# Gate and up products of a feed-forward network as seven block products per pair instead of eight

**Profile.** One profiled execution on the slowest core, in us unless ns is written; L12 is line 12 of the kernel. 1 busy time (PEld: TensorE's weight loads), 2 busy tenths in 40 slices (PEclk: granted clock), 3 DMA queues, 4 the chain that ended last, 5 costly groups with the idle time before them and its releaser, 6 DMA issues.

```text
span 2760.3 us, 35655 instructions
## 1 busy us (share of the span) xinstructions
PE 2667.5 (97%) x14914; PEld 2288.7 (83%) x14914; DVE 1239.2 (45%) x1728; ACT 954.3 (35%) x1441; POOL 657.1 (24%) x406
## 2 busy tenths in 40 slices
PE   7999999999988999999999999999999998999998
PEld 4888888888877888888888888888887787888887
DVE  5334433445497443443332533533225586533333
ACT  5232223323376233322231423223213375422232
POOL 2222222313177112232211122321011266000001
PEclk9999999999999999999999999999999999999999
DMA  6334333314430223433331233433212520233232
GB/s 232 100 109 143 115 107 107 124 52 135 118 73 1 75 94 107 133 122 104 107 118 51 71 114 123 129 100 99 70 61 86 157 62 16 85 92 106 84 103 81
DMA packets 77488, 273.75 MB, mean 99 GB/s; under 512 B 9488, under 2 KB 12816, under 8 KB 76304
## 3 DMA queue, kind: packets, MB, share of 16 engines
q1 hardware_dynamic: 77328, 271.48, 31.7%
HBM read 258.34 MB, written 13.11 MB: 98 GB/s over the span
## 4 chain that ended last, share of the span: by engine, by line
PE 87%; DVE 7%; ACT 2%; issue 2%; DMA 1%; POOL 0%; SPq 0%; DVEq 0%; ACTq 0%; POOLq 0%
PE ring L1427 74%; PE ring L1436 7%; DVE ptl L986 1%; DVE neg_max L963 1%; PE bank L1366 1%; PE row L1351 1%; DMA h<-x_t 1%; DVE wlo L1004 1%; ACT pth L788 1%; PE ring L1386 1%; DVE prob L976 1%; ACT whi L645 1%; DVE rstd L996 1%; DVE xl L1102 0%; PE ring L1334 0%
## 5 line engine op out<-in xcount | busy, mean ns | idle before, releaser
L1427 PE MATMUL ring<-xh,whi 128*128 128x512 f32 (+1 forms) x2712 | 752.5, 346 | 12.0 <-DVE wlo L1004 7.0
L1427 PE MATMUL ring<-xh,wlo 128*128 128x512 f32 (+1 forms) x2712 | 750.2, 345 | 0.0
L1427 PE MATMUL ring<-xl,whi 128*128 128x512 f32 (+1 forms) x2712 | 750.1, 345 | 0.0
L1004 DVE TENSOR_TENSOR wlo<-raw,whi 128x1024 fp32r<-128x1024 f32 (+1 forms) x280 | 391.4, 1398 | 522.3 <-ACT whi L645 521.7
L492 POOL TENSOR_TENSOR ada_tile<-ada_tile,cond_row 128x1024 f32<-128x1024 f32 x130 | 311.6, 2397 | 1062.0 <-DVE ada_prod L1011 1062.0
L1427 PEld LDWEIGHTS ring<-xh,whi 128*128 128x128 f32 x2712 | 468.0, 188 | 81.0 <-issue 8.7
L1427 PEld LDWEIGHTS ring<-xh,wlo 128*128 128x128 f32 x2712 | 469.3, 188 | 67.4
L1427 PEld LDWEIGHTS ring<-xl,whi 128*128 128x128 f32 x2712 | 469.5, 188 | 67.0
L645 ACT ACTIVATE whi<-raw 128x1024 fp32r<-128x1024 f32 (+1 forms) x280 | 314.4, 1123 | 99.3 <-PE ring L1427 84.9
L1427 PE MATMUL ring<-ah,wlo 128*128 128x512 f32 (+1 forms) x1078 | 298.8, 346 | 0.0
L1427 PE MATMUL ring<-al,whi 128*128 128x512 f32 (+1 forms) x1078 | 298.1, 346 | 0.0
(11 more groups left out here) (170 smaller groups left out, 2760.8 us busy)
## 6 DMA issues: line engine op xcount, KB each, us to landing
raw<-w_gu SPq DMA_DIRECT2D x176, 512.0 KB, 3.7
ada_tile<-w_turned SPq DMA_DIRECT2D x130, 512.0 KB, 3.7
raw<-w_down SPq DMA_DIRECT2D x64, 704.0 KB, 4.0
raw<-w_in SPq DMA_DIRECT2D x24, 512.0 KB, 3.7
raw<-w_out SPq DMA_DIRECT2D x16, 512.0 KB, 4.5
ada_first<-w_first SPq DMA_DIRECT2D x4, 1536.0 KB, 15.9
k<-qk_parts SPq DMA_DIRECT2D x16, 384.0 KB, 7.0
q<-qk_parts SPq DMA_DIRECT2D x8, 576.0 KB, 10.1
```

What stands on the lines that cost most here:

```text
L1004: dve.tensor_tensor(wlo[:, slot, 0:nk * P], raw[:, slot, 0:nk * P], whi[:, slot, 0:nk * P].bitcast(F32), ALU.subtract).then_inc(wlo_ready, 1)
L1427: last = pe.matmul(out[:, a:b], w, x[:, k, a:b], start=(i == 0 and m == 0), stop=(i == nk - 1 and m == 2))
```

**Starting point.**

| what | value |
|---|---|
| time, median of 3 runs | 2764.34 us (2761.88 to 2765.91) |
| the profiled execution: time, span | 2762.08 us, 2760.3 us |
| TensorE busy | 2667.5 us (97%) |
| VectorE, ScalarE, GpSimd busy | 1239.2, 954.3, 657.1 us (45, 35, 24%) |
| chain that ended last: TensorE's share | 87%, of it 74% in the line of the plain products |
| GpSimd's modulation product, 1024 columns | 2.397 us |
| ScalarE's rounding of a weight tile (1024 columns, some 1408) | 1.123 us |
| ScalarE's rounding of an activation (768 columns, some 512) | 0.793 us |

**Reference program.**

```python
def swiglu(x, w_gate, w_up, w_down):
    return (jax.nn.silu(x @ w_gate) * (x @ w_up)) @ w_down
...
    h = h + 0.5 * g1 * swiglu(modulate(rms_norm(h, p['g_ffn1']), s1, sc1), p['w1_gate'], p['w1_up'], p['w1_down'])
    hc = hc + 0.5 * g1c * swiglu(modulate(rms_norm(hc, p['g_ffn1']), s1c, sc1c), p['w1_gate'], p['w1_up'], p['w1_down'])
...
    h = h + 0.5 * g3 * swiglu(modulate(rms_norm(h, p['g_ffn2']), s3, sc3), p['w2_gate'], p['w2_up'], p['w2_down'])
```

**Patch.** In 20 of the 22 pairs of a stage, the 2 x 2 block product [gate; up] (128 features each) by two halves of the input features, with even and odd 128-token blocks as the columns, is worked out in Winograd's form of Strassen's scheme: seven block products of 4 feature blocks by half of the tokens, instead of eight. GpSimd forms four sums of weight blocks per pair and, once per stage, the four turned blocks of x; the sums are split into rounded part and rest like everything else. ScalarE copies three partial results from PSUM, VectorE adds them to others, and the last accumulate in PSUM. The first two pairs of a stage stay as they were. There are five groups (5, 4, 4, 4 and 5 pairs) instead of two. Weights are loaded and split in pieces of 512 columns, with 7 raw and 5 split buffers. The modulation takes one tile per pair or down product; its column sums write their unused product into PSUM.

```diff
-GROUPS = 2
-GF = NF // GROUPS
+BOUNDS = (0, 5, 9, 13, 17, 22)
+GROUPS = len(BOUNDS) - 1
+ROOM = 5
+PLAIN = 2
 W_IN_TILES, W_OUT_TILES = 12, 8
-FFN_TILES = 2 * NF + GROUPS * KD
+PIECE = 4 * P
+WHOLE_TILE = ((0, 4), (4, 8))
+PIECES, RAWS, AHEAD = 5, 7, 4
...
+                        a11, a21, a22, a12 = [raw("gu", w, i, u, half) for u, half in ((0, 0), (1, 0), (1, 1), (0, 1))]
+                        piece(a11)
+                        piece(None, sums=4 * mixed + 1)
+                        piece(None, sums=4 * mixed + 2)
+                        piece(a12)
+                        piece(a21, sums=4 * mixed + 3, frees=(a21,))
+                        piece(a11, sums=4 * mixed + 4, frees=(a11, a12))
+                        piece(a22, frees=(a22,))
+                        mixed += 1
...
-        raw = sb("raw", [P, 2, GF * P])
-        whi = sb("whi", [P, 2, GF * P], F32R)
-        wlo = sb("wlo", [P, 2, GF * P], F32R)
+        raw = sb("raw", [P, RAWS, PIECE])
+        whi = sb("whi", [P, PIECES, PIECE], F32R)
+        wlo = sb("wlo", [P, PIECES, PIECE], F32R)
...
+        th = sb("th", [P, 3, HALF, half], F32R, work)
+        tl = sb("tl", [P, 3, HALF, half], F32R, work + 18432)
+        sq = sb("sq", [P, 2, TOK], F32, work)
+        act_hi = sb("act_hi", [P, ROOM, TOK], F32R, work + 36864)
+        act_lo = sb("act_lo", [P, ROOM, TOK], F32R, work + 52224)
...
+        ada_junk = side
...
+        def pair_banks(i, w2):
+            return ring[pair_ring(i)][:, 0:w2], ring[0][:, 512:512 + w2], ring[1][:, 512:512 + w2]
...
+                pool.tensor_tensor(s_one[:], raw[:, a21 % RAWS], raw[:, a22 % RAWS], ALU.add).then_inc(s_done, 1)
...
+                pool.tensor_tensor(s_two[:], s_one[:], raw[:, a11 % RAWS], ALU.subtract).then_inc(s_done, 1)
+                pool.tensor_tensor(raw[:, a21 % RAWS], raw[:, a11 % RAWS], raw[:, a21 % RAWS], ALU.subtract).then_inc(s_done, 1)
...
+                pool.tensor_tensor(raw[:, a11 % RAWS], raw[:, a12 % RAWS], s_two[:], ALU.subtract).then_inc(s_done, 1)
...
+            def turned_sums():
+                base, done = X_STEPS * n, 4 * t_before(n)
+                parts = t_parts(s)
+                for p, (t1, c, a, b) in enumerate(parts):
+                    pool.wait_ge(x_ready, base + (KD * (p + 1) if len(parts) == 2 else X_STEPS))
+                    v = t1.rearrange("p k (b e q) -> p (k b) e q", e=2, q=P)
+                    nb = (b - a) // P // 2 * HALF
+                    e0, o0, e4, o4 = v[:, 0:nb, 0], v[:, 0:nb, 1], v[:, nb:2 * nb, 0], v[:, nb:2 * nb, 1]
+                    for x, (out, in0, in1) in enumerate(((e0, o0, e0), (o0, o4, o0), (o4, o4, e0), (e4, e4, o4))):
+                        if x in (2, 3):
+                            pool.wait_ge(traw_done, done + 4 * p + x)
+                        pool.tensor_tensor(out, in0, in1, ALU.subtract).then_inc(traw_done, 1)
...
+            for unit in s["units"][PLAIN:]:
+                if len(unit) == 2:
+                    g, d = unit
+                    if (g, d) == (GROUPS - 1, 0):
+                        act.preload_act_table(ACT.Sqrt)
+                    ada_next((n, *unit))
+                    for e in range(len(plan.parts(g))):
+                        ahead(s["down"][unit] + e)
+                    if open_pair is not None:
+                        round_product(open_pair)
+                        open_pair = None
+                    ada_slot((n, *unit))
+                    if g == GROUPS - 1:
+                        square_after(s, (GROUPS - 1) * KD, n, d, s["out_width"])
+                    continue
+                i = unit[0]
...
+                a_bank, b_bank, c_bank = pair_banks(i, w2)
+                ahead(q)
+                if open_pair is not None:
+                    round_product(open_pair)
+                open_pair = i
+                if i == PLAIN:
+                    round_turned(3)
+                act.wait_ge(piece_used, q + 1)
+                if k > 0:
+                    act.wait_ge(comb_done, 3 * k)
+                act.activation(m1[:, 0:w2], a_bank, ACT.Copy).then_inc(copy_done, 1)
+                ahead(q + 1)
+                act.wait_ge(piece_used, q + 2)
+                act.activation(m5[:, 0:w2], c_bank, ACT.Copy).then_inc(copy_done, 1)
+                ahead(q + 2)
+                act.wait_ge(piece_used, q + 3)
+                act.activation(u2[:, 0:w2], a_bank, ACT.Copy).then_inc(copy_done, 1)
+                ada_next((n, *unit))
+                ahead(q + 3)
+                if i == PLAIN and n in plan.first_ada:
+                    make_rows((0, 2, 3).index(n) + 2)
+                ahead(q + 4)
+                ada_slot((n, *unit))
+                ahead(q + 5)
+                act.wait_ge(comb_done, 3 * k + 3)
+                act.activation(c1[:, 0:width], c1[:, 0:width], ACT.Silu).then_inc(silu_done, 1)
+                ahead(q + 6)
...
+            def product_odd(i):
+                k = s["mixed"] + i - PLAIN
+                dve.wait_ge(silu_done, p0 + i + 1)
+                dve.wait_ge(comb_done, 3 * k + 2)
+                dve.tensor_tensor(c1_odd, c1_odd, in_blocks(c22[:, 0:w2]), ALU.mult)
+            def product_rest(i):
+                dve.wait_ge(silu_done, p0 + i + 1)
+                if i < PLAIN:
+                    dve.wait_ge(piece_used, s["pair"][i] + 4)
+                    dve.tensor_tensor(c1[:, 0:width], c1[:, 0:width], ring[1][:, 0:width], ALU.mult).then_inc(prod_done, 1)
+                else:
+                    dve.wait_ge(piece_used, s["pair"][i] + 7)
+                    dve.tensor_tensor(c1_even, c1_even, in_blocks(pair_banks(i, w2)[0]), ALU.mult).then_inc(prod_done, 1)
...
+                a_bank, b_bank, c_bank = pair_banks(i, w2)
+                if open_pair is not None:
+                    product_rest(open_pair)
+                ahead(q)
+                if open_pair is not None:
+                    rest_product(open_pair)
+                open_pair = i
+                if i == PLAIN:
+                    rest_turned(3)
+                ahead(q + 1)
+                ahead(q + 2)
+                ada_slot((n, *unit))
+                ahead(q + 3)
+                dve.wait_ge(piece_used, q + 4)
+                dve.wait_ge(copy_done, 3 * k + 1)
+                dve.wait_ge(alo_done, p0 + i)
+                dve.tensor_tensor(c1_even, in_blocks(b_bank), in_blocks(m1[:, 0:w2]), ALU.add).then_inc(comb_done, 1)
+                ahead(q + 4)
+                dve.wait_ge(piece_used, q + 5)
+                dve.wait_ge(copy_done, 3 * k + 2)
+                dve.tensor_tensor(c22[:, 0:w2], a_bank, m5[:, 0:w2], ALU.add).then_inc(comb_done, 1)
+                ahead(q + 5)
+                dve.wait_ge(piece_used, q + 6)
+                dve.wait_ge(copy_done, 3 * k + 3)
+                dve.tensor_tensor(c1_odd, in_blocks(c_bank), in_blocks(u2[:, 0:w2]), ALU.add).then_inc(comb_done, 1)
+                ahead(q + 6)
+                product_odd(i)
...
+            def block_product(bank, q, moving, start):
+                pe.wait_ge(wlo_ready, q + 1)
+                out = bank.rearrange("p (b q) -> p b q", q=P)
+                for k in range(HALF):
+                    w_h, w_l = (w[:, q % PIECES, k * P:(k + 1) * P] for w in (whi, wlo))
+                    x_h, x_l = moving(k)
+                    for m, (w, x) in enumerate(((w_h, x_h), (w_h, x_l), (w_l, x_h))):
+                        last = pe.matmul(out, w, x, start=(start and k == 0 and m == 0), stop=(k == HALF - 1 and m == 2),
+                                         skip_group_check=not start)
+                last.then_inc(piece_used, 1)
+            def x_block(k0, odd):
+                return lambda k: (of_x(xh, k0 + k, odd), of_x(xl, k0 + k, odd))
+            def t_block(x):
+                return lambda k: (of_t(th, x, k), of_t(tl, x, k))
+            def seven_products(i):
+                k, q = s["mixed"] + i - PLAIN, s["pair"][i]
+                g = max(g for g in range(GROUPS) if BOUNDS[g] <= i)
+                place = i - max(PLAIN, BOUNDS[g])
+                a_bank, b_bank, c_bank = pair_banks(i, w2)
+                if i == PLAIN:
+                    pe.wait_ge(silu_done, p0 + PLAIN)
+                elif g > 0 and place < 2:
+                    pe.wait_ge(resid_done, s["resid"] + KD * g - 1 + place)
+                else:
+                    pe.wait_ge(prod_done, p0 + i - 1)
+                block_product(a_bank, q, x_block(0, 0), True)
+                if i == PLAIN:
+                    pe.wait_ge(prod_done, p0 + PLAIN)
+                    pe.wait_ge(tlo_done, done + turned)
+                if place > 0:
+                    pe.wait_ge(comb_done, 3 * k)
+                block_product(c_bank, q + 1, t_block(0), True)
+                if i == PLAIN:
+                    pe.wait_ge(tlo_done, done + 2 * turned)
+                pe.wait_ge(copy_done, 3 * k + 1)
+                block_product(a_bank, q + 2, t_block(1), False)
```

(135 more changed lines are left out.)

649 lines of the change are left out of this document (383 added, 266 removed).

**After the run.** The edit cost 6.2% of the run time.

The change makes the kernel slower: 2935.6 us (median of 4 runs, 2932.77 to 2938.32) against 2763.88 us, a ratio of 1.0621 (95% interval 1.0603 to 1.0640). That is 171.7 us more, where 120 us less were forecast: 291.6 us are missing.

The account below looks back on a forecast made before the run. TensorE was taken to bound the stages that the change touches, so time follows what it streams: 2764 us less 141 gross gain plus 21 of waits gives 2644 us, range 2620 to 2685.

Parts of the forecast that it names:

- Block products of 384 columns take 0.1735 us, and a pair falls from 16.66 to 14.57 us: TensorE, gate and up pairs over 768 tokens: 2.09 us saved per pair, 125 us over 60 pairs.
- a forecast of 10.08: Last stage, 512 tokens: a pair falls from 10.90 to 10.08 us on TensorE, 16 us over 20 pairs.
- the gross gain of 141 us: TensorE, pairs of all stages: total saving forecast from fewer streamed columns, before any waits are added back.
- VectorE's 9.5 us and GpSimd's 7.2 us per pair fit into 14.6, and run ahead of TensorE, so little shows: Pairs: splits, combinations, column sum on VectorE, and sums and product on GpSimd, fit beside TensorE with little delay showing.
- A wait of about 1.3 us at each group of five, eight times, 11 us: Groups of five pairs: ScalarE splits a second down piece before rounding the last activation, delaying the fifth block; 11 us.
- 3.2 and 2.1 us against 4.2: Groups of five: buffer free after 3.2 us, then 0.4 + 0.8 + 0.9 us, too late for the fifth block at 4.2.
- 10 us for all dependent boundaries and the turned blocks: Waiting at the seven dependent boundaries and for the turned blocks of x at each stage's third pair: 10 us.
- The start of a stage: Each stage's third pair: waiting for the turned blocks of x, counted within the 10 us shared with the dependent boundaries.
- The strongest way to the other side: Pairs: in-order ScalarE and VectorE reach PSUM copies and combinations late; 2.5 us each, 200 us over 80; slower 0.04.

**Why the prediction was wrong.**

The main cause of the slowdown is an order of work, not an amount: it stands for 132 of the 291.6 us between forecast and measurement. At down products, ScalarE takes the modulation's column sum before it splits the next weights, so its split waits for GpSimd's product, that for VectorE's column sum, that for VectorE's split, and that for ScalarE's split before. One turn takes 6.67 us. Before the change a down product over 11 feature blocks lasted 11.6 us (93.1 us for eight, in which TensorE was never idle), and the same chain hid behind it. In five groups one over four blocks needs 4.35 us, and the chain sets the pace: eight took 46.8 us beside modulation and 34.8 us beside little of it. With only that sum moved behind the split the kernel took 2803.2 us, 132 less than 2935.6 and still 39 more than before the change; with the order kept and GpSimd's product at down products cut to an eighth of its columns it took 2776.3 us, 159 less. The second cause is GpSimd's new sums, which hold up VectorE: with most of them left out the kernel took 2832.1 us, 103.6 less. That run takes GpSimd's own time away too, but ScalarE waited for the weight sums for 9.4 us only in the whole kernel. Both causes are seen through the clock too, which falls behind long gaps and makes each cost more.

Point by point:

- *Block products of 384 columns take 0.1735 us, and a pair falls from 16.66 to 14.57 us.* Right. Undisturbed pairs took 14.7 us (73.5 us for five), and 10.05 us in the last stage (40.2 for four, in the run in which ScalarE's two orders were changed and GpSimd's sums cut) against a forecast of 10.08. At these rates TensorE had the gross gain of 141 us to give.
- *VectorE's 9.5 us and GpSimd's 7.2 us per pair fit into 14.6, and run ahead of TensorE, so little shows.* This is the step that failed. A sum of durations per engine says that work fits; it says nothing of when it comes. The sum was too small as well: in pairs with modulation VectorE was busy for 13.4 us a pair (53.7 us in 70 us, four pairs) and not 9.5, for its splits took 1.2 us there on average and not 0.70; GpSimd's 7.7 us (30.9 in four) were near the forecast. And it was made for the pairs alone; the down products, whose length the change cut from 11.6 to 4.35 us, were looked at only for a late rounding in the groups of five. At the down products of a group of four, ScalarE was busy for 12.7 us in a stretch of 47 us that ran at the chain's pace.
- *A wait of about 1.3 us at each group of five, eight times, 11 us.* Nearly right: the eight waits for the activation's rest are 1.25 us six times and 1.1 us in the last stage, 9.7 us, though the terms given for it (3.2 and 2.1 us against 4.2) come to 1.1. The groups of four have such a wait too, 0.36 us, and 0.96 us in the last stage; all 20 come to 15.9 us.
- *10 us for all dependent boundaries and the turned blocks.* Too small, for two reasons. ScalarE rounds the last pair's activation before it copies the first partial result: with the copy first alone the kernel took 2900.9 us, 34.7 less. And VectorE's subtractions stretch beside GpSimd's operations: a split of 512 columns, priced at 0.70 us, took 0.69 alone but 0.98 on average. With the weight sums and the turning of x cut to a fraction and nothing else touched, the kernel took 2832.1 us, 103.6 less.
- *The start of a stage,* in the same 10 us. It lost 59 us in four stages. The first two pairs, whose own products the change left alone, took 46.1 to 46.8 us in the three stages over 768 tokens (37.3 to 40.2 before) and 24.2 us in the last (17.7 before), 29 us more together: GpSimd's turning of x holds up VectorE's preparation of x. With the turning cut to a fraction they took 39.0 to 39.6 and 19.2 us. The three block pairs behind them took 50.2 to 51.0 us (39.3 in the last stage), against 43.7 (30.2) by the rates of the forecast, another 30 us.
- *The clock.* The sum left it out. The gaps bring it down: stretches at 1.2 GHz grew from 52.2 to 221.7 us. Products that start in such stretches, counted at half the distance between starts, lose 86 us after and 18 us before. That is part of every gain told here and was not measured by itself. The difference, 68 us, is the larger part of the 104 us that are missing in TensorE's busy time, which fell by 37 us and not by 141.
- *The strongest way to the other side: copies and combinations reach TensorE late and every pair loses 2.5 us, 2823 us, 4 in 100.* It named waits at the right operations but spread them evenly. They gather in the first pair behind down products, where the pairs of a group lose 11 us together (69.7 us against 4 x 14.7 = 58.8), and the down products themselves, which gave back some 90 of the 132 us when the modulation sum was moved, were not in it.

How the clock answers to one gap is seen in the timeline of TensorE after the change, at the third block product of the first pair behind a group of down products, which waits for ScalarE's copy of the first partial result (m):

```profile
205.51 0.69 PE L1775 MATMUL ring<-th,whi 128*128 128x384 f32 x1 [6.02 <-ACT m L880]
...
206.31 0.52 PE L1775 MATMUL ring<-th,wlo 128*128 128x384 f32 x1
206.63 0.52 PE L1775 MATMUL ring<-th,whi 128*128 128x384 f32 x1
```

and in the busy time of TensorE in the stretch behind it (us, busy, granted clock, DMA share, GB/s):

```profile
205.50:209.50 4.00, 3.99 (x12) 0.50 0.08 16
```

The gap is 6.02 us, and behind it products of 384 columns start every 0.32 us for 4 us, at 0.50 of the clock, against 0.174 us at the full clock.

The parts account for the miss. With the modulation sum moved behind the split and the partial result copied ahead of the rounding, the kernel took 2771.8 us: both orders together give back 163.8 us. GpSimd's sums cut on top of them give 106.5 more (2665.3 us), in all 270.3 of the 291.6 us. The remaining 21 us were not taken apart. The five groups in place of two stayed in every run, so what they cost besides the chain lies in these 21 us as well. In the trace with all three edits the first five pairs of a stage over 768 tokens still take 87.0 to 90.9 us, 10 to 14 more than the 77.0 that they need by the forecast's rates, where in the kernel before the first two pairs already took 4 to 7 us more than theirs. The gains of the orders and of the sums added almost exactly (the shorter sums gave 103.6 us with the orders as they were and 106.5 with them changed). With the sums kept whole on GpSimd, the changed orders stay 8 us above the kernel before (ratio 1.0033, 95% interval 1.0019 to 1.0047). Whether the scheme pays when its additions are done elsewhere than on GpSimd was not tried; the runs show it only with most of them left out.

**What to carry to other kernels.**

When a change shortens a phase, follow the side work that runs once per phase through all the engines' queues it passes, and compare one turn of that loop (6.67 us here) with the new length of the phase (4.35 us); an engine that is 27% busy, as ScalarE was there, can belong to what sets the pace. In each queue, put what the bottleneck waits for ahead of what waits for another engine. Add to an elementwise VectorE operation with two SBUF operands what is left of the GpSimd operation that it meets, and where TensorE will stand idle for microseconds again and again, count the stretches at half clock that come with it (46 of them here, among 254 gaps, most of them short).

**What the runs showed of the hardware.**

A VectorE operation with two SBUF operands took 2.18 to 2.20 us beside a GpSimd operation that reads SBUF and 0.47 us alone, for 256 columns; one with an operand in PSUM took 0.47 us in both. After the change, 493 splits of 512 columns that met no GpSimd operation took 0.67 to 0.70 us; the 275 that met one took 1.51 us on average, 2.89 at most. The Trainium skill, page "SBUF — State Buffer", section "Who interferes with whom", says that the two engines hold a shared pair of ports as an exclusive lock, and that a VectorE instruction with two SBUF inputs contends with a GpSimd instruction that reads SBUF. The traces agree: it is a wait for the GpSimd operation's end, not a proportional slowing. At the first stage's start, the operations of 256 columns ended 0.27 to 0.28 us behind the end of one of the four GpSimd operations (2.40 to 2.56 us each), and all 215 splits of 512 columns that took over 1 us ended 0.3 to 0.6 us behind the end of one.

At the full clock, matrix products that follow each other start every 0.013 us plus 0.418 ns per column in all three widths: 0.120 us at 256, 0.174 at 384, 0.227 at 512. At 1.2 GHz those of 384 columns start every 0.32 us.
